# Gate tiles of the channel mixing multiplied in plain fp32, their neighbours' residuals all on GpSimd

### What is the reference?

```python
def _conv_ffn(h, w_up, conv_w, conv_b, w_down, rows):
    u = h @ w_up                                # 1024 x 5632
    a, g = u[..., :FF_HIDDEN], u[..., FF_HIDDEN:]   # FF_HIDDEN = 2816
    a = _conv2d_3x3(a, conv_w, conv_b, rows)    # 16 rows of 64 tokens
    return (jax.nn.gelu(a, approximate=True) * g) @ w_down
...
hx = _modulate(x, norm2_g[l], mod_x[:, 3], mod_x[:, 4])
x = x + mod_x[:, 5] * _conv_ffn(hx, w_up[l], ff_conv_w[l], ff_conv_b[l], w_down[l], rows)
return _rmsnorm(x, final_g)
```

### What was edited?

All gate tiles become direct: TensorE multiplies the raw fp32 weights with the unrounded tokens `h2`, 128 columns wide. Their rounding, their residual, the copy `g_rest` and the addition `gate_sum` go. The remaining tiles from `a` 2 on (`a` and `d`) have their residuals made by GpSimd alone, and share the 7 split slots among themselves. A gate tile's raw buffer is loaded again once TensorE has multiplied it.

```diff
+GATE_TILES = {TILE["g", f] for f in range(FT)}
 def is_direct(n):
-    return TILE["a", 0] <= n < TILE["a", 0] + DIRECT
+    return n in GATE_TILES or TILE["a", 0] <= n < TILE["a", 0] + DIRECT
 def by_pool(n):
     if is_direct(n):
         return None
     if n >= TILE["a", 0]:
-        if n <= TILE["d", 0]:
-            return True
-        return n == TILE["d", FT - 1] or (n - TILE["a", 0]) % 3 != 2
+        return True
...
+IN_PARTS = [n for n in range(TILE["a", 0], N_W) if not is_direct(n)]
...
         def slots(n):
             if n >= TILE["a", 0]:
-                at = (n - TILE["a", 0] - DIRECT) % FS
+                at = IN_PARTS.index(n) % FS
                 return f_hi[:, at], f_lo[:, at]
...
             def gate_part(f, k):
-                e, (t_hi, t_lo) = ENTRY["g", f], tile(TILE["g", f], k)
-                own = slice(GRID, GRID + OWN)
-                mm(bank(e, 2 * OWN).rearrange("p (s t) -> p s t", t=OWN), t_hi, h2_pair[:, k, :, own],
-                   start=k == 0, stop=False)
-                return mm(bank(e, OWN), t_lo, h2_hi[:, k, own], start=False, stop=k == KT - 1)
+                return mm(bank(ENTRY["g", f], OWN), raw(TILE["g", f])[:, k, :], h2[:, k, GRID:GRID + OWN],
+                          start=k == 0, stop=k == KT - 1)
...
                 for _, name, f in parts:
-                    weights(TILE[name, f])
+                    if name == "g":
+                        pe.wait_ge(*loaded(TILE["g", f]))
+                    else:
+                        weights(TILE[name, f])
...
             for f in range(FT):
-                gate_rest(f)
...
                 if f + 2 < FT:
-                    hi_split(TILE["g", f + 2])
                     hi_split(TILE["d", f + 1])
...
-                if f:
-                    gate_sum(f)
-                else:
-                    dve.wait_ge(full, ENTRY["g", 0] + 1)
+                dve.wait_ge(full, ENTRY["g", f] + 1)
                 gated(f)
...
             pool.wait_ge(diag_ready, 1)
-            lo_split(TILE["g", 1])
```

More of the change, by code:

```diff
@@ L371, in layer @@
             ("cv", [P, 2, OWN], F32), ("cv_a", [P, OWN], F32), ("cv_b", [P, OWN], F32),
-            ("g_rest", [P, 2, OWN], F32), ("gl", [P, 2, OWN], F32), ("u_hi", [P, 2, OWN], F32R), ("u_lo", [P, 2, OWN], F32R))
+            ("gl", [P, 2, OWN], F32), ("u_hi", [P, 2, OWN], F32R), ("u_lo", [P, 2, OWN], F32R))
         (x1, sqsum, sq, wmask, fin, o_out, o_fin, st3, gate5row, window_ident, diag, root2, f_hi, f_lo, f_raw, h2_pair, h2, junk, cv, cv_a, cv_b,
-         g_rest, gl, u_hi, u_lo) = ffn
+         gl, u_hi, u_lo) = ffn
         gate5_diag = o_fin[:, :].rearrange("p (j n) -> p j n", n=P)
@@ L464, in layer @@
             "h2_ready h2_hi_ready h2_lo_ready gate5_ready row5_full row5_ready x1_turned")
-        gelu_ready, u_ready, uh_ready, g_rest_ready = sems("gelu_ready u_ready uh_ready g_rest_ready")
+        gelu_ready, u_ready, uh_ready = sems("gelu_ready u_ready uh_ready")
         sums_ready, o_ready, o_sum, o_mean, o_rms, of_ready = sems("sums_ready o_ready o_sum o_mean o_rms of_ready")
@@ L927, in hi_split @@
                 act.wait_ge(*loaded(n))
-                before = n - (FS if n >= TILE["a", 0] else WS)
+                if n >= TILE["a", 0]:
+                    at = IN_PARTS.index(n)
+                    if at >= FS:
+                        act.wait_ge(*tile_done(IN_PARTS[at - FS]))
+                    nc.scalar.copy(slots(n)[0], raw(n)).then_inc(hi_ready, 1)
+                    return
+                before = n - WS
                 if n in WITH_GATES:
@@ L934, in hi_split @@
                     before -= WS
-                if before >= (TILE["a", 0] + DIRECT if n >= TILE["a", 0] else 0):
+                if before >= 0:
                     act.wait_ge(*tile_done(before))
@@ L1194, in _ @@
             square_x1(KT - 1)
-            hi_split(TILE["g", 1])
             hi_split(TILE["d", 0])
@@ L1214, in gelu @@
                 fn(gl[:, f % 2, :], cv[:, f % 2, :], ACT.Gelu_apprx_tanh).then_inc(gelu_ready, 1)
-            def gate_rest(f):
-                e = ENTRY["g", f]
-                if f:
-                    act.wait_ge(full, e + 1)
-                    need(act, u_ready, f - 1)
-                    nc.scalar.copy(g_rest[:, f % 2, :], ps[:, e % RING, OWN:2 * OWN]).then_inc(g_rest_ready, 1)
             for f in range(FT):
-                gate_rest(f)
                 if f == 0:
@@ L1759, in grid_conv @@
                 vec.tensor_tensor(cv[:, f % 2, :], last, sums[0], ALU.add).then_inc(freed[e % RING], 1)
-            def gate_sum(f):
-                dve.wait_ge(g_rest_ready, f)
-                chain.step(vec.tensor_tensor(bank(ENTRY["g", f], OWN), g_rest[:, f % 2, :], bank(ENTRY["g", f], OWN), ALU.add))
             def gated(f):
```

### What did one profiled run look like?

One profiled execution on the slowest core, in us unless ns is written; L12 is line 12 of the kernel. 1 busy time (PEld: TensorE's weight loads), 2 busy tenths in 40 slices (PEclk: granted clock), 3 DMA queues, 4 the chain that ended last, 5 costly groups with the idle time before them and its releaser, 6 DMA issues.

```text
span 770.3 us, 17125 instructions; the slowest of 8 cores (757.1 to 770.3 us)
## 1 busy us (share of the span) xinstructions
PE 728.7 (95%) x5422; PEld 691.6 (90%) x5422; DVE 510.3 (66%) x1032; ACT 423.7 (55%) x908; POOL 356.1 (46%) x357
## 2 busy tenths in 40 slices
PE   3787999999999988999999999999999999999995
PEld 3787999999988878999899889999999979999994
DVE  3567986532357776546854686546777659999996
ACT  4667754443645545645666375654754545655653
POOL 1025345656043334243350463144555678877774
PEclk9669999999999999999999999999999999999998
DMA  8986446555331684433443315333357629977840
GB/s 243 287 263 202 138 153 198 180 209 171 110 110 13 82 156 99 148 79 114 140 136 85 135 60 127 118 79 118 134 179 260 200 103 301 325 268 258 260 150 28
DMA packets 37783, 123.60 MB, mean 160 GB/s; under 512 B 4476, under 2 KB 8752, under 8 KB 37696
## 3 DMA queue, kind: packets, MB, share of 16 engines
q1 hardware_dynamic: 37504, 122.40, 53.1%
q0 software_dynamic: 128, 0.08, 0.0%
q10 hardware_dynamic: 64, 0.03, 0.0%
HBM read 121.94 MB, written 0.56 MB: 159 GB/s over the span
## 4 chain that ended last, share of the span: by engine, by line
PE 68%; DMA 9%; DVE 8%; issue 6%; ACT 5%; POOL 2%; SPq 1%; ACTq 0%; DVEq 0%; POOLq 0%
PE ps L567 18%; PE ps L569 18%; PE ps L568 17%; DMA w_raw<-in_wts 6%; PE ps L742 4%; PE ps L882 4%; DMA a_bc<-a_rows 2%; ACT w_hi L937 2%; PE ps L884 1%; POOL w_lo L1824 1%; PE ps L908 1%; PE ps L753 1%; ACT ps L957 1%; PE ps L754 1%; DVE w_lo L1260 1%
## 5 line engine op out<-in xcount | busy, mean ns | idle before, releaser
L1824 POOL TENSOR_TENSOR w_lo<-w_raw,w_hi 128x256 fp32r<-128x256 f32 x252 | 221.1, 909 | 278.1 <-ACT w_hi L937 278.1
L567 PE MATMUL ps<-h_hi,w_hi 128*128 128x256 f32 (+2 forms) x640 | 199.9, 312 | 2.4 <-POOL w_lo L1824 1.8
L568 PE MATMUL ps<-h_lo,w_hi 128*128 128x256 f32 (+2 forms) x640 | 195.5, 306 | 0.0
L569 PE MATMUL ps<-h_hi,w_lo 128*128 128x256 f32 (+2 forms) x640 | 195.5, 305 | 0.0
L937 ACT CAST w_hi<-w_raw 128x1024 fp32r<-128x1024 f32 x110 | 114.4, 1046 | 32.7 <-DMA w_raw<-in_wts 21.4
L567 PEld LDWEIGHTS ps<-h_hi,w_hi 128*128 128x128 f32 x640 | 121.3, 190 | 8.9 <-issue 3.3
L568 PEld LDWEIGHTS ps<-h_lo,w_hi 128*128 128x128 f32 x640 | 121.3, 190 | 5.5
L569 PEld LDWEIGHTS ps<-h_hi,w_lo 128*128 128x128 f32 x640 | 121.2, 189 | 5.6
L1260 DVE TENSOR_TENSOR w_lo<-w_raw,w_hi 128x1024 fp32r<-128x1024 f32 x47 | 60.9, 1298 | 37.2 <-ACT w_hi L937 36.6
L944 ACT ACTIVATE w_raw<-w_raw,cs 128x128 f32<-128x128 f32 x256 | 78.4, 392 | 9.8 <-DMA w_raw<-in_wts 9.8
L1824 POOL TENSOR_TENSOR f_lo<-w_raw,f_hi 128x1024 fp32r<-128x1024 f32 x29 | 70.2, 2442 | 25.4 <-ACT f_hi L937 24.7
(11 more groups left out here) (293 smaller groups left out, 1790.8 us busy)
## 6 DMA issues: line engine op xcount, KB each, us to landing
w_raw<-in_wts SPq DMA_DIRECT2D x183, 512.0 KB, 5.1
f_raw<-in_wts SPq DMA_DIRECT2D x28, 512.0 KB, 6.2
x_in<-in_x SPq DMA_DIRECT2D x4, 512.0 KB, 8.4
x_in<-in_x SPq DMA_DIRECT2D x1, 2048.0 KB, 13.2
m_bc<-m_rows SPq DMA_DIRECT2D x16, 128.0 KB, 9.9
a_bc<-a_rows SPq DMA_DIRECT2D x16, 128.0 KB, 12.4
x_in<-in_ctx SPq DMA_DIRECT2D x1, 1024.0 KB, 7.5
x_win<-in_x SPq DMA_DIRECT2D x1, 1024.0 KB, 8.1
```

Source lines behind the costliest of these rows:

```text
L567: mm(dst, s_hi, m_hi, start=first, stop=False)
L568: mm(dst, s_hi, m_lo, start=False, stop=False)
L569: return mm(dst, s_lo, m_hi, start=False, stop=last)
L1824: ins = gp.tensor_tensor(slots(n)[1][:, part], gates_raw(n)[:, part], slots(n)[0][:, part].bitcast(F32), ALU.subtract)
```

### What were the times without the change?

| | before |
|---|---|
| time, median of 3 runs | 771.23 us |
| the profiled execution's own time | 772.19 us |
| its span (slowest core) | 770.3 us |
| span of the other cores | 757.1 to 767.3 us |
| PE busy | 728.7 us (95%) |
| DVE busy | 510.3 us (66%) |
| ACT busy | 423.7 us (55%) |
| POOL busy | 356.1 us (46%) |
| HBM read | 121.94 MB |

### What was expected?

The prediction took TensorE to bound the kernel in the channel mixing. Gate tiles' shorter passes (1.3 us) plus the copy and addition behind the last gate tile (0.8 us) gave 2.1 us less: 769.1 us, range 767.0 to 771.3 us.

### What happened to the run time?

Change in run time: -0.28%.

| | before | after |
|---|---|---|
| time, median of 11 runs | 771.77 us | 769.67 us |
| profiled execution: its time / its span | 772.19 / 770.3 us | 769.31 / 767.8 us |
| PE busy | 728.7 us | 721.8 us |
| DVE busy | 510.3 us | 463.1 us |
| ACT busy | 423.7 us | 398.7 us |

The ratio of after to before is 0.9972, with a 95% interval of 0.9959 to 0.9986: 2.2 us less, between 1.1 and 3.2. VectorE's busy time fell by 47 us and ScalarE's by 25 us, which is far more than the kernel gained.

A forecast was written before the change was run, and what follows sets the result against it.

The forecast's parts named there:

- TensorE bounds the stage, and the other engines' relief is worth nothing in the rounds: Channel mixing: TensorE runs without a gap, so less work on ScalarE and VectorE ends no wait of it in the rounds.
- The passes keep their number, 16 a gate tile, and become a little shorter: Gate tiles on TensorE: still 16 passes, at 0.112 us each, so 1.79 us a tile instead of 1.85.
- This gives 1.3 us over 21 gate tiles: Gate tiles in the channel mixing: 0.06 us less TensorE time each, 1.3 us over 21 tiles.
- Behind the last gate tile 0.8 us: End of the channel mixing: the product no longer waits for the last gate tile's copy and addition, 0.8 us.
- GpSimd keeps up with two tiles of three, and the loads come early enough: Channel mixing: GpSimd's residuals need 4.9 us of a 6.1 us round; nine raw buffers give 18 us for 6 us loads.
- The way to the other side, GpSimd too slow, near 795 us: Channel mixing: GpSimd falls to 3.64 us a tile, 1.2 us too long in 20 rounds, 795 us; chance of slower 0.06.
- The sum, 2.1 us: Whole kernel: 1.3 us from gate tiles plus 0.8 us behind the last one, giving 769.1 us.

### Why was the prediction right?

The main cause is TensorE's own time. It is busy without a gap through the rounds of the channel mixing, and a round (one hidden tile `a`, one gate tile, one tile `d` of the way down) fell from 6.13 to 6.04 us, which gave 1.7 us over 20 rounds; 0.8 us more came behind the last gate tile, where a copy and an addition had stood between TensorE and the next product. Together the stretch of the channel mixing went from 137.2 to 134.6 us, and the kernel from 771.77 to 769.67 us (ratio 0.9972, 0.9959 to 0.9986).

- **TensorE bounds the stage, and the other engines' relief is worth nothing in the rounds.** Right. With the gate tiles multiplied in plain fp32 but every rounding, residual, copy and combination kept, the round was 6.04 us too, and the stretch 135.3 us. VectorE was then recorded busy for 19 of 20 us, where the whole change leaves it at 10 to 13, and TensorE did not go faster for it.
- **The passes keep their number, 16 a gate tile, and become a little shorter: 1.85 to 1.79 us a tile.** Right: 1.78 to 1.80 us. The estimate came from fp32 passes of 129 columns elsewhere in the kernel (0.112 us each), and rows of nearly the same width carried over. The Trainium skill ("FP8 and Floating Point Precision", section TensorE Precision Notes) says that true fp32 takes four passes through the array. In this trace they stand as two records for each matmul: 48 records for the 24 plain fp32 matmuls that both kernels have at the start of the stage; whether a record stands for two of the four passes no run here shows.
- **This gives 1.3 us over 21 gate tiles.** The term was too small: the rounds gave 1.73 us. The gate tiles themselves gave what was forecast, 0.063 us each in 20 rounds or 1.26 us; the 21st, the last one, gave nothing, as what waited for it (the copy before, the product with the gate after) began 2.11 us after the tile's start before and 2.12 after. Some 0.5 us came from the neighbours, which the prediction took as unchanged: the `d` tile went from 1.283 to 1.265 us and the `a` tile from 2.987 to 2.977. They shorten when the gate tiles alone are multiplied in plain fp32 (1.265 and 2.977), and not when only the last gate tile is (1.283 and 2.988). What makes them shorter no run took apart.
- **Behind the last gate tile 0.8 us.** Right: the copy and the addition stood on the path for 0.84 us, and from the start of the last gate tile to the first addition at the end it went from 5.30 to 4.48 us, 0.82 less. With the last gate tile alone changed the tail gave 0.63 us, because the gate tile before it, with its copy and addition still there, held up its own `d` tile. So a part of the 0.8 needs that tile's copy and addition gone too, and the prediction named only the last one's.
- **GpSimd keeps up with two tiles of three, and the loads come early enough.** Right. GpSimd took 2.40 to 2.42 us a residual and was idle for a fifth of the time; the queue of loads waited 78 us for gate tiles to be multiplied, and TensorE waited for none of it.
- **The way to the other side, GpSimd too slow, near 795 us.** It did not happen, since a residual kept its 2.4 us. There is a real edge near it, though: with all three residuals of a round on GpSimd and the gate tiles as before the kernel took 790.55 us against 772.4, at 7.1 us a round. The move of the residuals by itself is worth nothing after the gate tiles are changed: with VectorE still making those of the way down the stretch was the same 134.6 us, and the ratio to before 0.9966.

The sum, 2.1 us, agrees with the timed ratio (2.2 us, 1.1 to 3.2), and the trace shows 2.55 in the stretch. The interval of the timed runs can't tell these two apart, so that the total came out so close is in part luck: one term was 0.4 us too small.

### What carries over to other kernels?

Where one engine is full, take the length of its round before and after, at the same point of the round; 47 us of busy time off VectorE moved nothing in the rounds here, and 0.09 us off TensorE's round moved 1.7. For a moving operand of 128 columns the split into fp32r parts buys nothing over plain fp32 on this evidence (1.85 against 1.79 us a tile), and it costs a rounding, a residual, a copy and an addition on other engines. The work that stays matters where the pipeline drains: copies that are hidden in every round stand on the path behind the last one.

### What did the runs show of the hardware?

VectorE's residual of 128 x 1024 took up to twice as long beside GpSimd's as without. In the kernel before it took 2.02 to 2.50 us in the channel mixing:

```profile
L1260 DVE TENSOR_TENSOR f_lo<-f_raw,f_hi x13: 2017/2391/2442, 640.0 to 748.2; 128x1024 fp32r<-128x1024 f32 x13
L1260 DVE TENSOR_TENSOR f_lo<-w_raw,f_hi x6: 2070/2499/2507, 645.6 to 735.8; 128x1024 fp32r<-128x1024 f32 x6
```

With the gate tiles' residuals gone and VectorE still making its own, GpSimd had only one a round and the two did not meet; the same operation took 1.22 us. GpSimd's own took 2.4 us either way. One meeting in the kernel before, in its timeline:

```profile
738.58 4.81 POOL L1824 TENSOR_TENSOR f_lo<-w_raw,f_hi 128x1024 fp32r<-128x1024 f32 x2 [1.32 <-ACT f_hi L937]
742.03 2.44 DVE L1260 TENSOR_TENSOR f_lo<-f_raw,f_hi 128x1024 fp32r<-128x1024 f32 x1
744.71 4.75 POOL L1824 TENSOR_TENSOR f_lo<-f_raw,f_hi 128x1024 fp32r<-128x1024 f32 x2 [1.32 <-ACT f_hi L937]
```

GpSimd ends at 743.39, and VectorE 1.1 us later, at 744.47: about the time that it needs alone. It is so in each of the 19 residuals that VectorE makes between 640 and 751 us: each starts while GpSimd is at one of its own, and ends 1.07 to 1.09 us after GpSimd does. The Trainium skill ("SBUF — State Buffer", section Who interferes with whom) says that a VectorE instruction with two inputs in SBUF and a GpSimd instruction that reads SBUF lock each other out for whole instructions; the trace agrees, in the one order that occurs here, GpSimd first. So a part of VectorE's busy time before was waiting, its 66% overstated its work, and a part of the 47 us by which it fell was never work.
